# S5 stage: rotation tables, kernel stores, stores of y and Toeplitz loads on other engines' DMA queues

### What is the reference?

```python
def s5_mixer(u, a_re, a_im, log_step, b_re, b_im, c_re, c_im, d_skip, w_glu, b_glu):
    ug = u.reshape(bsz, seq, S5_GROUPS, S5_GROUP)            # 64 groups of 16 channels
    bu_re, bu_im = einsum('blgh,gph->blgp', ug, b_re), einsum('blgh,gph->blgp', ug, b_im)
    for d in range(2):                                       # forwards and backwards
        ...                                                  # lb: a state's decay, a complex number
        st_re, st_im = associative_scan(lb, q * bu, axis=1, reverse=(d == 1))
        y_ssm += einsum('blgp,ghp->blgh', st_re, c_re[d]) - einsum('blgp,ghp->blgh', st_im, c_im[d])
    y = y_ssm.reshape(bsz, seq, D_MODEL) + d_skip * u
    h = gelu(y) @ w_glu + b_glu
    return h[..., :D_MODEL] * sigmoid(h[..., D_MODEL:])
```

### What was edited?

Three kinds of transfers go to other queues.

- `toeplitz_load` moves from SyncE's list to GpSimd's, all eight batches in a row, after GpSimd's last memset and ahead of its work for the GLU part. Its waits are the same.
- `k_save` becomes part of `kernel_out` on ScalarE, right behind the evacuation. `rotation_load` of batches 2 to 7 moves to ScalarE, ahead of y_out of batch b - 2; it waits for the products with the old table (`x_mul`) instead of the finished states. The loads for batches 0 and 1 stay with SyncE, that of batch 1 now ahead of the first stores of u.
- Of the eight stores of y ScalarE issues the first four and SyncE the last four, in every batch; before, this was so in the last batch only.

```diff
--- before.py
+++ after.py
@@ -619,21 +619,6 @@
                 sp.wait_ge(tab_saved[n % 2], 16 * (n // 2) + 16)
                 sp.dma_start(slots[b % 4][:, kind, :], tab_dram[n]).then_inc(slot_in[b % 4][kind], 16)
 
-            def k_save(b):
-                sp.wait_ge(k_evac, b + 1)
-                to = bass.AP(tensor=k_dram.tensor, offset=GB * b * KG, ap=[[KC // 2, P], [4 * KG, 2], [1, P]])
-                sp.dma_start(to, ks[:, b % 2]).then_inc(k_saved[b % 2], 16)
-
-            def toeplitz_load(b):
-                sp.wait_ge(k0_saved, 16)
-                sp.wait_ge(k_saved[b % 2], 16 * (b // 2) + 16)
-                if b >= 2:
-                    sp.wait_ge(within_done, b - 1)
-                for s_ in range(LC):
-                    at = (s_ + 1) * S5H
-                    sp.dma_start(tz[b % 2][s_:P:LC], k_dram[GB * b:GB * b + GB, :, at:at + P].rearrange("g h x -> h g x")
-                                 ).then_inc(t_in[b % 2], 16)
-
             def u_save(b):
                 sp.wait_ge(u5_done, b + 1)
                 sp.dma_start(u_dram[b].rearrange("g (c s) k -> (g c) (s k)", s=LC), u5[:, b, :]
@@ -650,8 +635,6 @@
                 sp.dma_start(turn_dram[n], turn_at[n]).then_inc(t_saved[n] if n < 5 else t_late, 16)
 
             def rotation_load(b):
-                if b >= 2:
-                    sp.wait_ge(x_done, 2 * (b - 1))
                 sp.dma_start(erot[:, b % 2].rearrange("p a g k -> p a (g k)"), turn_dram[b]).then_inc(e_in[b % 2], 16)
 
             def b_load(n):
@@ -673,41 +656,32 @@
                 rotation_load(0)
                 slot_load(2, 0)
                 slot_load(2, 1)
+                rotation_load(1)
                 u_save(0)
                 u_save(1)
                 u_lift(0)
                 u_lift(1)
-                rotation_load(1)
                 sp.wait_ge(k0_evac, 1)
                 to = bass.AP(tensor=k_dram.tensor, offset=LC * S5H, ap=[[KG, GB], [KC, S5H], [GB * KG, NB], [1, S5H]])
                 sp.dma_start(to, lag0).then_inc(k0_saved, 16)
-                k_save(0)
-                k_save(1)
                 u_save(2)
-                toeplitz_load(0)
+                slot_load(3, 0)
                 u_lift(2)
-                slot_load(3, 0)
                 u_save(3)
-                toeplitz_load(1)
                 slot_load(3, 1)
                 u_lift(3)
                 for b in range(4, NB):
                     u_save(b)
                 for b in range(NB):
-                    if b + 2 < NB:
-                        k_save(b + 2)
-                        rotation_load(b + 2)
-                        toeplitz_load(b + 2)
                     if b + 4 < NB:
                         u_lift(b + 4)
                         slot_load(b + 4, 0)
                         slot_load(b + 4, 1)
-                    if b == NB - 1:
-                        sp.wait_ge(y5_evac, b + 1)
-                        for t in range(LC // 2, LC):
-                            sp.dma_start(y_dram[b, :, :, t, :].rearrange("g c k -> c g k"),
-                                         gy[S5H * t:S5H * t + S5H, b % 2, :].rearrange("p (g k) -> p g k", g=GB)
-                                         ).then_inc(y5_saved[b % 2], 16)
+                    sp.wait_ge(y5_evac, b + 1)
+                    for t in range(LC // 2, LC):
+                        sp.dma_start(y_dram[b, :, :, t, :].rearrange("g c k -> c g k"),
+                                     gy[S5H * t:S5H * t + S5H, b % 2, :].rearrange("p (g k) -> p g k", g=GB)
+                                     ).then_inc(y5_saved[b % 2], 16)
                     sp.wait_ge(y5_saved[b % 2], 16 * LC * (b // 2 + 1))
                     if b >= 2:
                         sp.wait_ge(y5_gelu, b - 1)
@@ -995,6 +969,16 @@
                     pool.affine_select(out=blocks, in_=blocks, compare_op=ALU.is_ge, fill=NEVER, base=0,
                                        pattern=[[0, 2 * SB], [sign, P]], channel_multiplier=-sign).then_inc(cut_done, 1)
 
+            def toeplitz_load(b):
+                pool.wait_ge(k0_saved, 16)
+                pool.wait_ge(k_saved[b % 2], 16 * (b // 2) + 16)
+                if b >= 2:
+                    pool.wait_ge(within_done, b - 1)
+                for s_ in range(LC):
+                    at = (s_ + 1) * S5H
+                    pool.dma_start(tz[b % 2][s_:P:LC], k_dram[GB * b:GB * b + GB, :, at:at + P].rearrange("g h x -> h g x")
+                                   ).then_inc(t_in[b % 2], 16)
+
             s5_lambda()
             pool.wait_ge(v_pool, count[0])
             for n in range(GT):
@@ -1039,6 +1023,8 @@
             pool.memset(mrow0[:, :, NCH:NCH + 1], 0.0).then_inc(s5_zero, 1)
             pool.wait_ge(u5_done, KD)
             pool.memset(mrow1[:, :, NCH:NCH + 1], 0.0).then_inc(s5_zero, 1)
+            for b in range(NB):
+                toeplitz_load(b)
             for r in (4, 5, 6):
                 for m in range(1, KD - 2):
                     add_square(r, m)
@@ -1290,6 +1276,15 @@
                             act.wait_ge(k_saved[b % 2], 16 * (b // 2))
                         act.activation(ks[:, b % 2].rearrange("p h q -> p (h q)"), pe_y[:, 0:2 * P], ACT.Copy
                                        ).then_inc(k_evac, 1)
+                        act.wait_ge(k_evac, b + 1)
+                        to = bass.AP(tensor=k_dram.tensor, offset=GB * b * KG, ap=[[KC // 2, P], [4 * KG, 2], [1, P]])
+                        act.dma_start(to, ks[:, b % 2]).then_inc(k_saved[b % 2], 16)
+
+                    def rotation_load(b):
+
+                        act.wait_ge(x_mul, 4 * (b - 2) + 4)
+                        act.dma_start(erot[:, b % 2].rearrange("p a g k -> p a (g k)"), turn_dram[b]
+                                      ).then_inc(e_in[b % 2], 16)
 
                     def y_out(b):
 
@@ -1300,7 +1295,7 @@
                             act.wait_ge(y5_saved[b % 2], 16 * LC * (b // 2))
                         act.activation(gy[:, b % 2, :], pe_s[:], ACT.Copy).then_inc(y5_evac, 1)
                         act.wait_ge(y5_evac, b + 1)
-                        for t in range(LC if b < NB - 1 else LC // 2):
+                        for t in range(LC // 2):
                             act.dma_start(y_dram[b, :, :, t, :].rearrange("g c k -> c g k"),
                                           gy[S5H * t:S5H * t + S5H, b % 2, :].rearrange("p (g k) -> p g k", g=GB)
                                           ).then_inc(y5_saved[b % 2], 16)
@@ -1345,6 +1340,8 @@
                         if b == NB - 1:
                             for m in range(4, NB - 2):
                                 g5_split(m)
+                        if b + 2 < NB:
+                            rotation_load(b + 2)
                         y_out(b)
                         if b == NB - 2:
                             act.wait_ge(y5_full, NB - 3)
```

### What does the profiler show before the change?

The page is one execution under the profiler, slowest core; times in us unless marked ns, Lnnn a source line. Parts: engine busy times, 40 slices in busy tenths (PEclk is TensorE's granted clock), DMA queues, the critical chain, the costliest instruction groups (busy, mean ns, idle before and its releaser), DMA issues.

```text
span 1614.5 us, 20223 instructions
## 1 busy us (share of the span) xinstructions
PE 1524.3 (94%) x7365; PEld 1239.1 (77%) x7365; DVE 1189.5 (74%) x1371; ACT 718.8 (45%) x1091; POOL 243.5 (15%) x244
## 2 busy tenths in 40 slices
PE   7989999999989999999999979889999999999996
PEld 6757777677677788888877759888888888888884
DVE  5687778668787989988898978675686676653356
ACT  4554454444644555234445342233365555532242
POOL 0254211020127500030075200000100000000000
PEclk9989999999999999999999997779999999999998
DMA  4334225144225433543436588732322323332221
GB/s 140 85 121 131 79 66 170 52 144 127 69 66 96 126 118 133 196 140 126 153 117 209 181 277 266 241 87 95 101 91 92 104 91 94 114 98 89 93 93 59
DMA packets 192235, 199.01 MB, mean 123 GB/s; under 512 B 47887, under 2 KB 178527, under 8 KB 188063
## 3 DMA queue, kind: packets, MB, share of 16 engines
q1 hardware_dynamic: 183518, 196.04, 38.3%
q10 hardware_dynamic: 8640, 1.97, 0.6%
HBM read 169.47 MB, written 28.51 MB: 123 GB/s over the span
## 4 chain that ended last, share of the span: by engine, by line
PE 72%; DVE 16%; issue 5%; DMA 3%; ACT 2%; SPq 1%; POOL 0%; DVEq 0%; ACTq 0%
PE ring L2084 21%; PE ring L2094 21%; PE ring L2085 21%; DVE w_lo L1463 2%; PE pe_s L2370 2%; PE ring L2350 1%; DVE cc L1585 1%; DMA s_k<-tri 1%; DMA w_raw<-in_ssd_w_out 1%; DVE ytmp L1759 1%; DVE zs L1765 1%; DVE fwd L1623 1%; SPq L634 1%; PE pe_e L2307 1%; PE pe_s L2105 1%
## 5 line engine op out<-in xcount | busy, mean ns | idle before, releaser
L2084 PE MATMUL ring<-uh,w_hi 128*128 128x512 f32 x1160 | 458.9, 396 | 11.2 <-DVE cc L1585 3.7
L2085 PE MATMUL ring<-ul,w_hi 128*128 128x512 f32 x1160 | 454.1, 391 | 0.0
L1057 ACT ACTIVATE w_hi<-w_raw 128x1024 fp32r<-128x1024 f32 (+1 forms) x233 | 239.5, 1029 | 438.5 <-PE ring L2085 349.9
L1463 DVE TENSOR_TENSOR w_lo<-w_raw,w_hi 128x1024 fp32r<-128x1024 f32 (+1 forms) x233 | 287.4, 1234 | 162.6 <-PE ring L2094 144.6
L2094 PE MATMUL ring<-uh,w_lo 128*128 128x512 f32 x1160 | 288.5, 391 | 7.4 <-DVE w_lo L1463 7.4
L2084 PEld LDWEIGHTS ring<-uh,w_hi 128*128 128x128 f32 x1160 | 218.9, 189 | 63.9 <-issue 10.8
L2094 PEld LDWEIGHTS ring<-uh,w_lo 128*128 128x128 f32 x1160 | 218.0, 188 | 54.6 <-DVE w_lo L1463 8.9
L2085 PEld LDWEIGHTS ring<-ul,w_hi 128*128 128x128 f32 x1160 | 219.0, 189 | 47.2 <-issue 1.6
L2084 PE MATMUL ring<-gh,w_hi 128*128 128x512 f32 x480 | 189.0, 394 | 4.1 <-ACT w_hi L1057 2.8
L2085 PE MATMUL ring<-gl,w_hi 128*128 128x512 f32 x480 | 188.0, 392 | 0.0
L1972 DVE SCALAR_TENSOR_TENSOR cc<-cin,par,cc 128x512 f32<-128x512 f32 x176 | 129.6, 797 | 1.0 <-ACT cc L1397 1.0
(11 more groups left out here) (329 smaller groups left out, 2053.8 us busy)
## 6 DMA issues: line engine op xcount, KB each, us to landing
w_raw<-in_ffn_w_up SPq DMA_DIRECT2D x88, 512.0 KB, 3.5
w_raw<-in_ffn_w_down SPq DMA_DIRECT2D x40, 512.0 KB, 3.5
w_raw<-in_ssd_w_in SPq DMA_DIRECT2D x32, 512.0 KB, 4.0
s_tables<-tab SPq DMA_DIRECT2D x16, 1024.0 KB, 4.9
slot<-s_tables SPq DMA_DIRECT2D x16, 1024.0 KB, 7.5
fwd<-log_decays SPq DMA_DIRECT2D x16, 512.0 KB, 5.2
w_raw<-in_ssd_w_out SPq DMA_DIRECT2D x16, 512.0 KB, 3.5
w_raw<-in_ple_w_gate SPq DMA_DIRECT2D x16, 512.0 KB, 3.4
```

The source lines that it names most:

```text
L1057: act.activation(w_hi[u % 2][:, 0:n], w_raw[:, u % 2, 0:n], ACT.Copy).then_inc(hi_done, 1)
L1463: dve.tensor_tensor(w_lo[u % 2][:, 0:n], w_raw[:, u % 2, 0:n], w_hi[u % 2][:, 0:n].bitcast(F32), ALU.subtract).then_inc(lo_done, 1)
L2084: pe.matmul(o, wh[:, k, c], rh[:, k0 + k, :], start=first and k == 0, stop=False)
L2085: mm_ = pe.matmul(o, wh[:, k, c], rl[:, k0 + k, :], start=False, stop=False)
```

### How fast was the old version?

| | |
|---|---|
| time, median of 3 runs | 1618.51 us (1618.40 to 1618.68) |
| span of the profiled execution, first to last instruction | 1614.5 us |
| TensorE busy (matmul) | 1524.3 us, 94% |
| VectorE busy | 1189.5 us, 74% |
| ScalarE busy | 718.8 us, 45% |
| GpSimd busy | 243.5 us, 15% |
| SyncE's DMA queue (q1) | 196.04 MB, 38.3% of 16 engines' span |
| ScalarE's DMA queue (q10) | 1.97 MB, 0.6% |

### What did the forecast say?

Bound: SyncE's in-order queue, whose successive round trips delay VectorE's tables. Of 18.46 us of waits, 1.5 (start), 4.6 (TensorE) and 2.3 (one table) remain: 10.1 us less, span 1604.4, plus 4.0 gives 1608.4 us; range 1602.5 to 1614.5.

### Did it help?

Faster: a run takes 0.55% less time than it did.

The changed kernel takes **1609.53 us** (median of 13 runs, 1604.26 to 1613.21) beside 1618.40 us for the kernel before (13 runs, 1614.83 to 1628.44); the ratio is 0.9945 with a 95% interval of 0.9933 to 0.9958, so 6.8 to 10.8 us less. The forecast was 1608.4 us, in a range of 1602.5 to 1614.5. The profiled execution's span fell from 1614.5 to 1606.5 us, and VectorE's end of the S5 stage from 1074.56 to 1066.57: both 8.0 us. So nothing more was won or lost behind the stage. (The medians differ by 8.9 us; the profile shows one execution of each kernel.)

The account below looks back on a forecast made before the run.

Parts of the forecast that it names:

- The mechanism: SyncE's queue in the S5 loop: round trips follow one another, making rotation tables late; 16.6 of VectorE's 18.46 us idle.
- Start, 1.5 us: S5 start: transfers ahead of the saves of u make lifts 1.5 us later; VectorE starts at 958.2 instead of 956.66.
- GpSimd's price, 1.1 us a load: Toeplitz loads on GpSimd: each issue costs 1.1 us, between 0.60 and 2.03; eight cost 8.8 us a batch.
- 1.7 us from the last issue to the block: First Toeplitz block: TensorE begins 1.7 us after the last issue ends, so the block is there at 967.6.
- Batch 3 at 1000.1, batch 4 at 1014.8: VectorE in the S5 loop: batch 3 starts when TensorE's drive is ready, batch 4 when its rotation table lands.
- The sum: VectorE's end of the S5 stage: 1064.5 instead of 1074.56, 10.1 us less.
- The 4.0 us between span and time: Whole kernel: runs lie 4.0 us above the profiled span; kept, so span 1604.4 becomes 1608.4 us.
- The signs: Profile if right: idle about 8 us, batches 5-7 without erot waits, issues 0.9-1.4 us, products near 967.6, no kernel-store waits.
- One sign of being wrong: Profile if wrong: ScalarE waits for the load of y; other such signs were issues above 1.6 us or tables landing late.
- Transfers no faster (0.20): Rival, S5 loop: with DMA engines at 80%, tables land as slowly as before; 6.3 us gained, 1612.2 us; chance 0.20.
- GpSimd as the bound (0.13): Rival, Toeplitz issues: at 2.03 us each GpSimd becomes the bound and the kernel slower, 1635 us; chance 0.13.
- GpSimd as cheap as SyncE (0.11): Rival, Toeplitz issues: at 0.65 us each, first block at 964.0, batch 3 at 996.5, kernel 1604.8 us; chance 0.11.

Follow-up runs that it names:

- The parting runs: Kernel before with only rotation loads (batches 2-7) moved: 1618.46 us; only Toeplitz loads moved: 1613.45 us; changed kernel with those rotation loads back on SyncE: 1618.53 us.
- the run with the gapless TensorE: Changed kernel with reordered first loads on SyncE, plus 40 idle transposes before the first within-chunk products and 14 before batch 0's outputs: 1610.18 us, ratio 0.9954.
- Quarters: Changed kernel with every Toeplitz load cut into four, 32 issues a batch on GpSimd: 1633.81 us, ratio 1.0097.
- The run with the new start order: Changed kernel with first lifts and lag-0 store ahead of slot load (2, 1) and rotation load 1, batch 3 slots held until first Toeplitz block landed: 1603.74 us.
- halves of Toeplitz loads: Changed kernel with every Toeplitz load cut into two, 16 issues a batch on GpSimd: 1611.08 us, ratio 0.9958.
- stores of y on ScalarE: Changed kernel with all eight stores of y back on ScalarE, except in the last batch: 1611.99 us, ratio 0.9960.

### Why was the prediction right, and where its terms were off?

*The mechanism* was right: an in-order queue whose round trips follow one another, worth nearly all of VectorE's waits for erot. The parting runs add what the prediction did not say: the Toeplitz loads' move brings most of the gain, and the move of the tables, which are what VectorE waits for, brings nothing alone.

*Start, 1.5 us:* it measured 2.6. The cause was taken as a transfer's time in the queue; what the rows show is that TensorE idles for the lift and then works at the lower clock (11.90 us for 7.33), which no term held.

*GpSimd's price, 1.1 us a load:* this is the term that was mis-sized most. It measured 0.525, below the lower bound of 0.60 that the same transfer on SyncE gave. The first block came at 968.88 instead of 967.6 all the same, because a second term was off in the other direction: 1.7 us from the last issue to the block, taken from before, measured about 8. That the two errors nearly cancel is luck. The Trainium skill's figure for GpSimd's path ("DMA: Bandwidth & Descriptors", Specifications), from which the prediction estimated 1.0 us an issue, is a time to the first byte; the measurement decides, and it is half of that estimate.

*Batch 3 at 1000.1, batch 4 at 1014.8:* measured 1001.72 and 1014.28. Batch 4 had no wait: its table was issued at 1006.61 instead of the 1009.3 that I read off ScalarE's order (see the last section). In its place batch 6 waited 2.34 us, because its table (issued 1031.42) went out beside two slots (1028.16) and four stores of y. The sum counted one such wait, of 2.3 us, in another batch.

*The sum,* 10.1 us of VectorE, measured 8.0; of the 2.1 us missing, 1.1 are the start and 0.8 the wait in batch 2, if the idle times are added up. Followed along the path, the first block came 1.3 us late, batch 3 with it 1.6 us late, batch 4 0.5 us early, and batch 6 then lost 2.3 us that the sum did not have there.

*The 4.0 us between span and time:* they are not all time around the span. The profiled execution of the changed kernel has a span of 1606.5 and a time of 1608.24 us, 1.7 more. The execution that was profiled before must have been some 2.3 us quicker than the median of its runs, and the changed kernel's was 1.3 us quicker than its own. So 1608.4 beside 1609.53 looks nearer than the 10.1 us beside 8.0 are.

*The signs:* idle times in all (7.6 us for about 8), no wait for kernel stores, and 968.88 for 967.6 came as forecast or near it. The price of 0.9 to 1.4 us did not, nor did batches 5 to 7 without a wait for erot. One sign of being wrong did show: ScalarE waited for the load of y (2.22 us at batch 3's Gelu) and with it held the table of batch 7 until 1046.18; VectorE did not wait for that one.

*Transfers no faster (0.20):* not in the changed kernel, where table loads of ScalarE landed in 5.6 us. But the run with the gapless TensorE looks like this rival: when the loop runs quicker, tables land in 10.3 us. The Trainium skill's rule ("DMA: Bandwidth & Descriptors", Issuing engines are not separate DMA queues) agrees with what happens there, and not with the change itself: what was saved was not only the time of issuing but waits of up to 8.3 us that had other transfers behind them.

*GpSimd as the bound (0.13):* the arithmetic was right, only the price wasn't there. Quarters cost 4 x 0.501 = 2.00 us a load; for 2.03 the prediction gave 1635 us, and 1633.81 were measured. The lock-out that the Trainium skill tells of ("SBUF — State Buffer", Who interferes with whom) isn't seen: 64 issues at 525 to 754 ns while VectorE was busy 75.5 of 85 us. The same section of the Trainium skill gives TENSOR_TENSOR no two-port mode. VectorE's rows in this loop are TENSOR_TENSOR and scans, so the trace does not go against it.

*GpSimd as cheap as SyncE (0.11):* the price came true, even lower, and its 1604.8 us did not, as the block then waited for its landing. The run with the new start order comes near that time, 1603.74, but by other steps: in its profile batch 3 starts at 1000.03, where this rival had 996.5.

### What carries over to other kernels?

Where one in-order queue holds several round trips, moving the late transfer out may gain nothing: look for the waits that stand ahead of it in the same queue, and move those first. When a transfer goes to another engine, price its landing among the transfers of that moment before its issue, and order the early loads by when each is wanted. A short idle of TensorE can cost more than its length, but curing it pays only as far as the transfers keep up. And with a start that scatters by some us from one execution to the next, one profile of a run does not tell an effect of that size.

### What was not expected of the hardware?

In this trace a DMA issue of ScalarE does not wait for the activations ahead of it in the list, so what the section on the kernel before says, that what is issued later waits behind what is issued earlier, is not true of them. In the changed kernel's timeline the table of batch 4 goes out 3.5 us before the Gelu that stands ahead of it:

```profile
1006.61 0.35 ACTq L1286 DMA_DIRECT2D erot<-s_turns  x1
...
1010.08 0.63 ACT L1307 ACTIVATE u<-cin 128x512 f32<-128x512 f32 x1
1010.61 0.58 ACT L1296 ACTIVATE sq<-pe_s 128x512 f32<-128x512 f32 x1
```

A wait ahead of it does hold it: the table of batch 7 went out at 1046.18, in the same moment as the Gelu of batch 3 that had waited 2.22 us for y.

TensorE's clock stayed at 0.50 through more than 20 us of work without a gap (968.88 to 992 in the changed kernel) after idle times of 2.16 and 1.02 us. With the idle times filled by transposes, it stayed at 1.00 to 1000 us over the same products. When it falls is not settled by these runs: it was 0.50 behind a wait of 1.24 us in one run and 1.00 behind one of 1.35 us in another.

And the landing of the first lift scatters. In the five runs with SyncE's start as changed whose lifts went out at 950 to 953 us, VectorE began anywhere from 958.4 (halves of Toeplitz loads) to 963.4 (stores of y on ScalarE). That is as much as most of the effects measured here.
